# Hybrid retention and short-convolution block: rotary products ahead of row statistics, more banks and buffers at four waits, and a split last tile

### Which function is being tuned?

```python
u = rmsnorm(x, norm1_w) * (1.0 + sc1) + sh1          # sh*, sc*, g* from silu(c) @ w_ada + b_ada
q, k, v, og, cb, cc, cx, ga, gb = split(u @ w_in)    # 1024 -> 8192 columns
qh, kh = rotary(q, positions), rotary(k, positions) * 128 ** -0.5
ret = head_groupnorm(retention(qh, kh, v), ret_gn_w) # 4 heads; a state is carried from chunk to chunk
y_ret = (silu(og) * ret) @ w_ret_out
y_conv = (cb * causal_conv3(cc * cx, conv_w)) @ w_conv_out
h = x + g1 * ((sigmoid(ga) * y_ret + sigmoid(gb) * y_conv) @ w_o)
u2 = rmsnorm(h, norm2_w) * (1.0 + sc2) + sh2
h = h + g2 * (square(relu(u2 @ w_ff1)) @ w_ff2)      # 4096 hidden columns
out = rmsnorm(h, final_norm_w)
```

### What was edited?

- `p_k` takes banks 0 to 3 for tiles 0 to 3, and 0 and 1 in turn from tile 4 on.
- The row statistic of pair 2 is issued behind the rotary products of tile 0. At the end of the loop the last pair's square is issued at tile 14 in place of 13, and its statistic and scaling behind the transposes of `m_tpart(0, 1)`.
- `m_evict` has two buffers in turn for its ScalarE product. Two blocks are evicted before the products of blocks 6 and 7, the rest behind them; block 6 goes to bank 1 and block 7 to bank 4.
- In the convolution the four transpose parts of a group of main tiles are issued two behind group 1 and two behind group 2 of each four, one by ScalarE and one by VectorE each (before: two, one, one).
- The last tile's product is formed and evicted in two halves of 256 columns. Its first 512 columns are multiplied by the norm's weights beforehand and scaled on ScalarE, and its store goes out in two halves on two queues.

```diff
@@ -580,7 +580,7 @@
 
         def p_k(t):
             g, ti = t // 4, t % 4
-            b = t % 2
+            b = t % 4 if t < 4 else t % 2
...
@@ -640,17 +640,16 @@
         for kp in range(4):
             p_tpart(0, kp, 4 + kp, "act" if kp % 2 == 0 else "dve")
         pair_do(0)
-        pair_do(1)
         cload(flagc[:, :], flag_d, "flagc")
         cload(convw[:, :], convw_d, "convw")
         MA = [4, 5, 6, 7]
-        sq_at = (0, 1, 3, 4, 5, 8, 9, 12, 13)
+        sq_at = (0, 1, 3, 4, 5, 8, 9, 12, 14)
         for t in range(16):
             g, i = t // 4, t % 4
             p_k(t)
             if n_next[2] < n_next[1]:
                 pair_do(2)
-            if n_next[1] < n_next[0]:
+            if t != 15 and n_next[1] < n_next[0]:
                 pair_do(1)
             if t >= 3:
                 p_m(t - 3, range(4), MA)
@@ -677,12 +676,15 @@
         MT = [scr[7 + k // 4][:, (k % 4) * 256:(k % 4 + 1) * 256].bitcast(BF16) for k in R8]
         MTk = [SH(7 + k // 4, (k % 4) // 2) for k in R8]
 
+        me_ctr = [0]
+
         def m_evict(k, b):
-            bt = scr[6][:, 512:1024]
+            bt, btk = ((scr[6][:, 512:1024], [SH(6, 1)]), (Z[:, 7, 1024:2048].bitcast(F32), [("Z", 7, 2), ("Z", 7, 3)]))[me_ctr[0] % 2]
+            me_ctr[0] += 1
             S.op("act", lambda e: e.activation(out=bt, in_=kbar, func=AF.Copy, scale=mT[:, 8 + k:9 + k]),
-                 reads=[SH(6, 0), ("mT", 8)], writes=[SH(6, 1)])
+                 reads=[SH(6, 0), ("mT", 8)], writes=btk)
             S.op("dve", lambda e: e.scalar_tensor_tensor(out=MT[k], in0=pa[b], scalar=mT[:, k:k + 1], in1=bt, op0=ALU.mult, op1=ALU.add),
-                 reads=[("pa", b), SH(6, 1), ("mT", 0)], writes=[MTk[k]])
+                 reads=[("pa", b), ("mT", 0)] + btk, writes=[MTk[k]])
 
...
@@ -699,6 +701,8 @@
         for t in range(12):
             p_m(t, [5], [3])
         m_tpart(0, 1, 0, "act")
+        pair_do(1)
+        pair_do(2)
         p_m(13, range(4), MA)
         m_tpart(0, 2, 1, "dve")
@@ -710,11 +714,12 @@
         for t in range(16):
             mm(pa[0], ("pa", 0), ones_bf[:, :], ["ones"], kd_ap[t], [kd_key[t]], t == 0, t == 15)
         S.op("act", lambda e: e.copy(out=kbar, in_=pa[0]), reads=[("pa", 0)], writes=[SH(6, 0)])
-        for k in range(6):
-            m_evict(k, (MA + [2, 3])[k])
-        for k, b in ((6, 4), (7, 5)):
+        m_evict(0, 4)
+        m_evict(1, 5)
+        for k, b in ((6, 1), (7, 4)):
             for t in range(16):
                 p_m(t, [k], [b])
+        for k, b in ((2, 6), (3, 7), (6, 1), (4, 2), (5, 3), (7, 4)):
             m_evict(k, b)
...
@@ -790,11 +795,9 @@
                     n = c_groups[0]
                     c_groups[0] += 1
                     if n < 12:
-                        if n % 4 == 1:
-                            m_tpart(1 + n // 4, 0, nbank(), "act")
-                            m_tpart(1 + n // 4, 1, nbank(), "dve")
-                        elif n % 4 > 1:
-                            m_tpart(1 + n // 4, n % 4, nbank(), "act")
+                        if n % 4 in (1, 2):
+                            m_tpart(1 + n // 4, 2 * (n % 4) - 2, nbank(), "act")
+                            m_tpart(1 + n // 4, 2 * (n % 4) - 1, nbank(), "dve")
                         if n in (0, 1, 6, 7):
                             norm_tail()
...
@@ -1296,18 +1299,31 @@
                 sumsq(h2a[:, tt, :], ("h2a", tt), 48 + t)
                 xi = load_h1(t, 1)
                 b = f_banks[tt]
-                for f in range(32):
-                    slot, skey = sl[f // 8]
-                    mm(pa[b], ("pa", b), hid_ap(f, tt * 128, (tt + 1) * 128), hid_keys(f, [tt // 4]),
-                       slot[:, f % 8, :], [skey], f == 0, f == 31)
-                    if tt == 7 and f % 8 == 7:
-                        ring_rel(skey)
-                S.op("dve", lambda e, b=b: e.tensor_tensor(out=gb_t, in0=pa[b], in1=G_t[:, 512:1024], op=ALU.mult),
-                     reads=[("pa", b), "G"], writes=[SH(2, 1)])
-                S.op("dve", lambda e, xi=xi: e.tensor_tensor(out=h1b[xi], in0=gb_t, in1=h1b[xi], op=ALU.add),
-                     reads=[SH(2, 1), h1k[xi]], writes=[h1k[xi]])
+                lastt = mb == 1 and tt == 7
+                oi = 3 + tt % 3
                 col = 64 + t
-                sumsq(h1b[xi], h1k[xi], col)
+                parts = ((0, 512, b),) if not lastt else ((0, 256, f_banks[0]), (256, 512, b))
+                if lastt:
+                    S.op("dve", lambda e, tt=tt, oi=oi: e.tensor_tensor(out=scr[oi][:, 0:512], in0=h2a[:, tt, :], in1=fnw[:, 0:512], op=ALU.mult),
+                         reads=[("h2a", tt), SH(7, 0), SH(7, 1)], writes=[SH(oi, 0)])
+                for c0, c1, b in parts:
+                    for f in range(32):
+                        slot, skey = sl[f // 8]
+                        mm(pa[b][:, 0:c1 - c0], ("pa", b), hid_ap(f, tt * 128, (tt + 1) * 128), hid_keys(f, [tt // 4]),
+                           slot[:, f % 8, c0:c1], [skey], f == 0, f == 31)
+                        if tt == 7 and f % 8 == 7 and c1 == 512:
+                            ring_rel(skey)
+                    S.op("dve", lambda e, b=b, c0=c0, c1=c1: e.tensor_tensor(out=gb_t[:, c0:c1], in0=pa[b][:, 0:c1 - c0], in1=G_t[:, 512 + c0:512 + c1], op=ALU.mult),
+                         reads=[("pa", b), "G"], writes=[SH(2, 1)])
+                    S.op("dve", lambda e, xi=xi, c0=c0, c1=c1: e.tensor_tensor(out=h1b[xi][:, c0:c1], in0=gb_t[:, c0:c1], in1=h1b[xi][:, c0:c1], op=ALU.add),
+                         reads=[SH(2, 1), h1k[xi]], writes=[h1k[xi]])
+                    pc = col if c1 == 512 else 0
+                    S.op("act", lambda e, xi=xi, c0=c0, c1=c1, pc=pc: e.activation(out=junk[:, c0:c1], in_=h1b[xi][:, c0:c1], func=AF.Square,
+                                                                                  accum_out=ss[:, pc:pc + 1]),
+                         reads=[h1k[xi]], writes=[SH(2, 0), ("ss", pc)])
+                    if c1 == 256:
+                        S.op("dve", lambda e, t=t: e.tensor_tensor(out=ss[:, 48 + t:49 + t], in0=ss[:, 48 + t:49 + t], in1=ss[:, 0:1], op=ALU.add),
+                             reads=[("ss", 48 + t), ("ss", 0)], writes=[("ss", 48 + t)])
                 S.op("dve", lambda e, t=t: e.tensor_tensor(out=var[:, 48 + t:49 + t], in0=ss[:, 48 + t:49 + t], in1=ss[:, 64 + t:65 + t], op=ALU.add),
                      reads=[("ss", 48 + t), ("ss", col)], writes=[("var", 48 + t)])
...
-                oi = 3 + tt % 3
-                S.op("dve", lambda e, tt=tt, oi=oi, col=col: e.scalar_tensor_tensor(out=scr[oi][:, 0:512], in0=h2a[:, tt, :], scalar=rstd[:, col:col + 1],
-                                                                                    in1=fnw[:, 0:512], op0=ALU.mult, op1=ALU.mult),
-                     reads=[("h2a", tt), ("rstd", col), SH(7, 0), SH(7, 1)], writes=[SH(oi, 0)])
+                if lastt:
+                    S.op("act", lambda e, oi=oi, col=col: e.activation(out=scr[oi][:, 0:512], in_=scr[oi][:, 0:512], func=AF.Copy, scale=rstd[:, col:col + 1]),
+                         reads=[("rstd", col), SH(oi, 0)], writes=[SH(oi, 0)])
+                else:
+                    S.op("dve", lambda e, tt=tt, oi=oi, col=col: e.scalar_tensor_tensor(out=scr[oi][:, 0:512], in0=h2a[:, tt, :], scalar=rstd[:, col:col + 1],
+                                                                                        in1=fnw[:, 0:512], op0=ALU.mult, op1=ALU.mult),
+                         reads=[("h2a", tt), ("rstd", col), SH(7, 0), SH(7, 1)], writes=[SH(oi, 0)])
                 S.op("dve", lambda e, xi=xi, oi=oi, col=col: e.scalar_tensor_tensor(out=scr[oi][:, 512:1024], in0=h1b[xi], scalar=rstd[:, col:col + 1],
                                                                                     in1=fnw[:, 512:1024], op0=ALU.mult, op1=ALU.mult),
                      reads=[h1k[xi], ("rstd", col), SH(7, 0), SH(7, 1)], writes=[SH(oi, 1)])
-                out_ops.append(dma("act", y_out[t * 128:(t + 1) * 128, :], scr[oi][:, :], SK(oi), [("yout", t)], ("yst", oi)))
+                if lastt:
+                    for n, q in ((0, "act"), (1, "sp")):
+                        out_ops.append(dma(q, y_out[t * 128:(t + 1) * 128, n * 512:(n + 1) * 512], scr[oi][:, n * 512:(n + 1) * 512], [SH(oi, n)],
+                                           [("yout", t, n)], ("ylast", n)))
+                else:
+                    out_ops.append(dma("act", y_out[t * 128:(t + 1) * 128, :], scr[oi][:, :], SK(oi), [("yout", t)], ("yst", oi)))
```

### What did one profiled run look like?

The page is one execution under the profiler, slowest core; times in us unless marked ns, Lnnn a source line. Parts: engine busy times, 40 slices in busy tenths (PEclk is TensorE's granted clock), DMA queues, the critical chain, the costliest instruction groups (busy, mean ns, idle before and its releaser), DMA issues.

```text
span 1303.2 us, 18942 instructions; the slowest of 8 cores (1295.8 to 1303.2 us)
## 1 busy us (share of the span) xinstructions
PE 1217.7 (93%) x6198; PEld 582.1 (45%) x6320; DVE 516.2 (40%) x957; ACT 432.3 (33%) x732; POOL 485.4 (37%) x501
## 2 busy tenths in 40 slices
PE   2577999999999999999899999999999999999997
PEld 0243444444444455555444444454444444444443
DVE  5465466776422267776217333420000450000145
ACT  2363454222212147777532223343320113331011
POOL 1268000100100068887654222256640136663012
PEclk9888999999999999999999999999999999999999
DMA  9949810576744220000682222994645549845223
GB/s 170 207 124 192 147 48 1 80 114 93 101 67 65 32 51 1 2 2 1 100 144 81 97 99 81 177 211 66 94 69 79 118 136 184 131 65 92 46 90 129
DMA packets 86016, 123.30 MB, mean 95 GB/s; under 512 B 4640, under 2 KB 69152, under 8 KB 85920
## 3 DMA queue, kind: packets, MB, share of 16 engines
q0 software_dynamic: 67632, 70.26, 37.6%
q1 hardware_dynamic: 15984, 43.43, 10.2%
q10 hardware_dynamic: 2304, 8.39, 1.7%
HBM read 175.54 MB, written 16.78 MB: 148 GB/s over the span
## 4 chain that ended last, share of the span: by engine, by line
PE 86%; DMA 5%; DVE 3%; issue 2%; ACT 2%; POOL 1%; DVEq 0%; POOLq 0%; ACTq 0%; SPq 0%
PE PS L306 83%; DMA ring<-w_in 3%; PE PS L481 1%; DMA scr<-x_main 1%; DVE AR L985 1%; PE PS L1023 1%; DMA scr<-x_pre 1%; ACT Z L489 1%; DVE Y L468 0%; ACT X L489 0%; DVE scr L441 0%; POOL Z L1123 0%; PE PS L950 0%; PE PS L947 0%; ACT Y L457 0%
## 5 line engine op out<-in xcount | busy, mean ns | idle before, releaser
L306 PE MATMUL PS<-X,ring 128*128 128x512 bf16 x2506 | 566.7, 380 | 12.7 <-ACT scr L1047 5.9
L306 PEld LDWEIGHTS PS<-X,ring 128*128 128x128 bf16 x2560 | 249.9, 98 | 309.4 <-issue 16.1
L306 PE MATMUL PS<-ring,Z 128*128 128x512 bf16 x869 | 207.2, 389 | 15.9 <-DVE scr L564 6.0
L306 PEld LDWEIGHTS PS<-ring,Z 128*128 128x128 bf16 x896 | 88.8, 100 | 124.0 <-issue 27.6
L1286 DVE TENSOR_TENSOR AR<-PS,G_t 128x512 f32<-128x512 f32 x16 | 11.1, 692 | 294.9 <-PE PS L306 294.9
L1267 ACT ACTIVATE scr<-PS 128x512 f32<-128x512 f32 x128 | 76.3, 597 | 140.8 <-PE PS L306 89.5
L306 PE MATMUL PS<-Y,ring 128*128 128x512 bf16 x506 | 119.5, 379 | 0.3
L306 PE MATMUL PS<-ring,X 128*128 128x512 bf16 x493 | 115.3, 379 | 3.4 <-DVE AR L985 2.6
L306 PE MATMUL PS<-ring,Y 128*128 128x512 bf16 x501 | 112.7, 379 | 0.6
L1270 POOL TENSOR_TENSOR Z<-scr 128x512 bf16<-128x512 f32 x64 | 67.0, 1050 | 37.9 <-ACT scr L1267 32.0
L1270 POOL TENSOR_TENSOR Y<-scr 128x512 bf16<-128x512 f32 x64 | 66.6, 1041 | 36.9 <-ACT scr L1267 31.4
(11 more groups left out here) (167 smaller groups left out, 1342.9 us busy)
## 6 DMA issues: line engine op xcount, KB each, us to landing
ring<-w_ff POOLq DMA_DIRECT2D x32, 1024.0 KB, 9.1
ring<-w_in POOLq DMA_DIRECT2D x17, 1024.0 KB, 21.8
ring<-w_ada POOLq DMA_DIRECT2D x12, 1024.0 KB, 11.9
scr<-x_main SPq DMA_DIRECT2D x23, 512.0 KB, 7.2
scr<-h1s SPq DMA_DIRECT2D x32, 256.0 KB, 4.9
y<-scr ACTq DMA_DIRECT2D x16, 512.0 KB, 4.6
h1s<-scr SPq DMA_DIRECT2D x12, 512.0 KB, 5.5
scr<-x_pre SPq DMA_DIRECT2D x8, 512.0 KB, 13.7
```

What stands on the lines that cost most here:

```text
L306: S.op("pe", lambda e: e.matmul(out, lhsT, rhs, start=start, stop=stop), reads=list(lkeys) + list(rkeys), writes=[okey])
```

### How long did it take before?

| | |
|---|---|
| time, median of 3 runs | 1303.54 us (1303.44 to 1304.1) |
| the profiled execution's own time | 1304.79 us |
| span of its slowest core (all cores) | 1303.2 us (1295.8 to 1303.2) |
| TensorE busy (PE) | 1217.7 us, 93% of the span |
| VectorE (DVE), ScalarE (ACT), GpSimd (POOL) busy | 516.2, 432.3, 485.4 us |
| chain of work that ended last, by engine | PE 86%, DMA 5%, DVE 3%, issue 2%, ACT 2%, POOL 1% |
| PE busy tenths in the first five slices of 32.6 us | 2 5 7 7 9 |
| 16 matmuls of 128x512 in a row on PE at 135.05 us | 3.62 us |

### What was expected?

TensorE, busy 93% of the span, was taken to bound the kernel, so idle time removed there should reach the end nearly whole. The five terms sum to 14.7 us, taken as 13 for later x loads: 1290.5 us, range 1286 to 1296.

### Did it help?

The edit saved 0.89% of the run time.

| | before | after |
|---|---|---|
| median of the runs | 1303.82 us (1303.44 to 1305.6) | 1293.26 us with one run of 1522.3, 1292.18 us without it (1290.87 to 1294.35) |
| ratio, 95% interval | | 0.9911 (0.9898 to 0.9925) |
| the profiled execution's own time | 1304.79 us | 1290.87 us |
| spans of the eight cores, least to most | 1295.8 to 1303.2 us | 1284.4 to 1289.3 us |
| median span of the cores, per die | 1299.0 and 1297.8 us | 1286.1 and 1287.1 us |

The kernel is about 0.9% faster.

The account below looks back on a forecast made before the run.

Parts of the forecast that it names:

- Tile 15: End of the k tiles: of 7 us in TensorE's stop and the slow 12 matmuls behind it, 4.5 us saved.
- State blocks: At the state blocks: TensorE's stop of 2.5 us is refilled with other products, saving 2.5 us.
- Conv transposes: First matmul of each convolution token block: transposes finished a group earlier save 3.3 of 3.8 us.
- The start: Start of the k tiles: four banks and a later statistic release tile 0, saving half of 6.0 us: 3 us.
- The end: Last tile: 0.75 us moved to ScalarE and 1.2 from halving, less 0.5 for narrow matmuls: 1.4 us saved.
- the way to a slower kernel: Group 1's transposes, sharing banks 2 and 3, wait longer; later tiles slip, narrow end costs: about 1307 us; chance slower 0.03.

### Why was the prediction right?

It forecast 1290.5 us, within 1286 to 1296; 1293.26 us were measured (1292.18 over the runs that the ratio uses), and the reason it gave, TensorE's stops around the state and the convolution, is the one the runs show. The main cause of the gain is that TensorE no longer stands still at two places and stands still for less at a third, and that its clock falls less often behind them: over the cores' medians, the stretch with tile 15 took 59.8 us in place of 63.5, the state blocks 10.4 in place of 14.7, and the first half of the convolution 89.8 in place of 95.0. The edits for these three places with the second eviction buffer, without the rest of the change, took 1288.7 and 1293.29 us, where the kernel before took 1304.4.

That the total came so close is partly luck. All five terms were off in size, one of them in sign: the state blocks and the convolution gave 1.9 and 1.8 us more than forecast, the start, the end and tile 15 about 2.3, 1.7 and 0.8 us less, and the errors mostly cancel.

- **Tile 15, forecast 4.5 us.** Right in the mechanism; it measured 3.7 us. The statistic that waited for a late x tile (landed at 120.83 us, core 0 before) no longer stands ahead of the rotary products; with this edit alone the ratio was 0.9971, some 3.8 us. TensorE's wait fell from between 2.9 and 5.5 us on the cores of the kernel before to 2.0 on every core. The 12 matmuls behind it took 5.05 us on core 0 before, and 2.75 us on six cores after, but 4.44 on the other two.
- **State blocks, forecast 2.5 us.** The stop at the state blocks was to be refilled with other products, and it was. Mis-sized: the stretch lost 4.35 us on six cores (14.71 to 10.36) and 2.66 on two (13.02 to 10.36). The term counted the idle time and left out the low clock behind it. Two windows of the kernel before show it; each runs from the column sums to the halo products, with the same idle time of 2.5 us (us of PE, PEld, DVE, ACT, POOL busy, then the granted clock, DMA share, GB/s). Core 0:

```profile
135.00:148.00 13.00, 10.44 (x51) 4.68 (x50) 3.75 (x5) 5.66 (x9) 0.00 (x0) 1.00 1.13 137
```

Core 1, and a part of its window:

```profile
129.40:144.10 14.70, 12.20 (x52) 5.11 (x50) 4.50 (x6) 6.41 (x10) 0.00 (x0) 0.88 1.13 156
137.30:139.00 1.70, 1.70 (x6) 0.60 (x4) 0.75 (x1) 0.75 (x2) 0.00 (x0) 0.50 1.11 139
```

On core 1 the clock fell to its lower level of 1.2 GHz for a part of the stretch: 0.12 of 14.7 us is 1.8 us, and the two stretches differ by 1.7. The two cores that were spared here (0 and 5) lost 1.7 us to the clock in the convolution instead, as the next but one point shows; cores 4 and 7 lost it at both. The Trainium skill, TensorE: Matmul & The Clock Gate, Part 1, says that the array has two clock levels, half and full, and that activity sets which. The trace agrees: 1.00 in the window of core 0, and 0.50 in the part of core 1's that follows the stop of 2.5 us.
- **The second buffer, for which the prediction had no term.** It is what keeps the state blocks' gain. With the new order and one buffer the state blocks took 10.4 us too, but the kernel took as long as before (ratio 1.001), since the evictions, one every 1.75 us, were still running when the convolution began, and its first half took 101.4 us. With the second buffer as well the ratio was 0.9953 and that half 94.5 us. The sum of stops on TensorE could not show this: before, ScalarE's first copy in the convolution came 2.2 us behind TensorE's first products there (152.06 and 149.89 us, core 0), with the order alone 5.5 us.
- **Conv transposes, forecast 3.3 us.** The waits for the transposes were to go by finishing them a group earlier, and they did; this edit alone brings the first half of the convolution from 95.0 to 89.8 us (ratio 0.9967, some 4.3 us in all). Mis-sized: 5.1 in the medians. The waits are 3.5 us on six cores and 3.8 on two. On four cores the half took 94.1 us, though the clock stayed at 1.00: 3.5 of the 4.3 us above 89.8 are the waits, and the rest fits the first matmul behind each of five stops, 0.38 us in the rows against 0.23 in a row (an estimate). On the other four it took 95.8 to 96.2 us, because the clock fell behind the longest stop. Here are core 1 and then core 4 of the kernel before, with the same stop of 1.83 us and the same 41 matmuls:

```profile
195.54 0.38 PE L306 MATMUL PS<-X,ring 128*128 128x512 bf16 x1 [1.83 <-ACT X L489]
196.21 9.01 PE L306 MATMUL PS<-X,ring 128*128 128x512 bf16 x41 [0.29 <-ACT X L489]
...
199.76 0.38 PE L306 MATMUL PS<-X,ring 128*128 128x512 bf16 x1 [1.83 <-ACT X L489]
200.43 10.70 PE L306 MATMUL PS<-X,ring 128*128 128x512 bf16 x41 [0.29 <-ACT X L489]
```

- **The start, forecast 3 us.** Four banks and a later statistic were to take away half of a wait of 6.0 us for tile 0's rotary products. This step failed, and it began from a misread row: of the 6.0 us in two stops only 4.75 stood at the start. The other 1.25 came at 111.11 us, at a late tile that the four banks do not touch, and it is still there after (1.26 at 111.82):

```profile
57.06 5.30 PE L306 MATMUL PS<-ring,Z 128*128 128x512 bf16 x16 [4.75 <-DVE scr L564]
...
111.11 1.89 PE L306 MATMUL PS<-ring,Z 128*128 128x512 bf16 x8 [1.25 <-DVE scr L564]
```

Tile 4 came 1.7 us sooner after tile 0 (21.2 us, against 22.9 as the median of the seven kernels with the old start), and from tile 0 to the column sums 0.7 us were left (81.3 against 82.0 with the same end of the k tiles), which is less than the cores of one kernel differ by (3 us or more). TensorE's stops were joined rather than removed: between tile 0 and tile 4 they add up to 6.8 to 10.4 us on the eight cores after, and to 7.3 to 10.5 before. The timelines of VectorE and TensorE after, core 7, show why:

```profile
62.07 0.17 DVE L461 TENSOR_SCALAR var<-ss 128x2 f32<-128x2 f32 x1 [1.98 <-ACT Y L457]
62.17 0.69 DVE L562 TENSOR_TENSOR scr<-PS,AR 128x512 f32<-128x512 f32 x1
...
63.61 0.37 PE L481 MATMUL PS<-ident_s,Y 128*128 128x128 bf16 x2 [7.33 <-DVE scr L564]
```

The products of tile 2 stand behind the statistic of the next pair, which waits for the square of an x tile; in the chain of waits a load ends at 60.73 us, the square at 61.97. TensorE had formed k of four tiles by 55.4 us, but the transposes that now share tile 2's bank waited 7.33 us for these products. The prediction named that sharing as the way to a slower kernel; it took most of the gain back and no more. The x loads set the pace here: this one was issued at 49.60 us, since the program lets it wait for the weights of k, which landed at 48.21. Issuing it earlier was not tried.
- **The end, forecast 1.4 us.** Work moved from VectorE to ScalarE (0.75 us) and the halving (1.2) were to save more than narrow matmuls cost (0.5); for the 1.2 and the 0.5 no row was given. This step failed in sign: the time from the last matmul to the end of the span grew from 8.4 to 8.6 us. The narrow matmuls cost 0.1. The first half was complete at 1277.2 us, but VectorE took it up at 1280.28, behind the norm of the tile before and the new 0.68 us product; then it waited for ScalarE's row sum of that half and began on the second half at 1282.10, 1.4 us after the last matmul, where the whole tile was begun 0.1 us after it. The rows before show the parts, with the last matmul's end at 1294.92:

```profile
1295.02 0.69 DVE L1305 TENSOR_TENSOR scr<-PS,G_t 128x512 f32<-128x512 f32 x1 [0.88 <-PE PS L306]
...
1298.05 0.55 POOL L1316 TENSOR_TENSOR rstd<-var,mhalf 128x1 f32<-128x1 f32 x1 [5.11 <-DVE var L1313]
...
1300.32 0.34 ACTq L238 DMA_DIRECT2D y<-scr  x1
```

From the last matmul to GpSimd's power took 3.13 us before and 3.65 after (1280.67 to 1284.32), so the halving, with the new product ahead of it, lost 0.5 us. From there to the issue of the last store took 2.27 us before and 1.49 after (1284.32 to 1285.81): the scaling on ScalarE saved its 0.8. Together 0.26 us were left, and from the issue to the end the two half stores took 3.5 us, the one before 2.9. The Trainium skill, Perfetto Trace Analysis, Tensor Engine Instruction, calls VectorE and ScalarE strict FIFO, which this order agrees with. Why the half stores end later was not tried.

The three stretches named above differ by 13.2 us between the two profiled executions, which themselves differ by 13.9 (1304.79 and 1290.87 us); the medians of the runs differ by 11.6 (1303.82 and 1292.18). The rest is loads that landed otherwise (the first product of k came at 46.6 us before and 48.3 after, as the median) and the long stretch from the convolution's second half to the last matmul, which varies by 3 to 6 us between the cores of any one kernel.

### What carries over to other kernels?

Read a stop of TensorE with the matmuls behind it, and on all cores: here a stop of 2.5 us cost 2.7 on two cores and 4.35 on six (13.0 and 14.7 us, against 10.36 without it), and the two cores that were spared lost 1.7 us behind a later stop. When a row gives a sum of several waits, look where each of them stands before counting it for one place. When an order frees TensorE, look at what the engines behind it still have to finish at that moment; here a chain of two engines through one buffer turned the whole gain into a loss in the next stage, and a second buffer kept it. Before halving a last tile, ask whether the engine that takes the first half is free when it is done; here it was not, for 3.1 us.

### What did the runs show of the hardware?

Behind stops of 1.8 to 2.5 us the granted clock fell on some cores and not on others, with the same instructions in one execution: behind 2.5 us on six of eight cores (14.7 us for the stretch, 13.0 on the other two), behind 1.83 us on four of eight (41 matmuls in 10.70 us, or in 9.01). In the four kernels with tile 15's later statistic, behind a stop of 2.0 us, 12 matmuls took 4.44 us on 9 of 32 cores and 2.75 on 23. Where no stop was left, all eight cores took 89.84 us for the same stretch, to 0.01.
